# A first pass over the expert keys with tokens as the stationary side, and a second norm shared by three engines

## The diff under test

The new first pass takes four key blocks at once: 128 tokens by 128 features of h are the stationary side, and 512 columns (four blocks of 128 experts) move, so that a loaded piece is a quarter of the features of four blocks (`rows_product`). A sum is spread over four pieces, in two PSUM banks (two tiles of 128 tokens) that alternate with two others. ScalarE does a GELU of 128 x 512 for either bank after every fourth piece. A piece is loaded in runs of 512 elements instead of 2048. The stored table and the indices into it follow the new order.

In the second norm VectorE keeps the multiply by the root, ScalarE scales and shifts the prompt's tokens, GpSimd those of the samples. The first two query blocks run side by side, group by group of four chunks (`first_blocks`), and the last two saves of the residual are issued ahead of the first query loads.

```diff
+            save_x(14)
+            save_x(15)
             sp.wait_ge(prod_made, KC)
             for n in range(3):
                 load_block(a["w_q"][n], n, n)
-            save_x(14)
-            save_x(15)
             sp.dma_start(p_keys, a["keysT"].rearrange("p (c n) -> p c n", n=NK)).then_inc(small_in, 16)
-            for n in range(3, NQ + 2):
+            for n in range(3, NQ):
                 sp.wait_ge(blk_made, n - 2)
-                load_block(a["w_q"][n] if n < NQ else a["peer_ut"][n - NQ], n, n % 3)
-            with sp.Fori(0, (NK - 2) // 3) as i:
-                for k in range(3):
-                    sp.wait_ge(blk_made, i * 3 + (NQ + k))
-                    load_block(a["peer_ut"][i * 3 + (2 + k)], None, (NQ + 2 + k) % 3)
+                load_block(a["w_q"][n], n, n % 3)
+            for n in range(NQ, NB_ROWS):
+                s, q = divmod(n - NQ, 4)
+                sp.wait_ge(blk_made, n - 2)
+                sp.dma_start(blk_raw[n % 3].rearrange("p (i x) -> p i x", i=4),
+                             a["peer_ut"][4 * s:4 * s + 4, :, 512 * q:512 * q + 512].rearrange("i p x -> p i x")
+                             ).then_inc(blk_in[n % 3], 16)
 ...
+            h2c = h2T[:, :].rearrange("p (c t) -> p c t", t=T)
+            mod, sc9 = (x[:, :].rearrange("p (c n) -> p c n", n=NCOND) for x in (modT, scaleg))
+            for g in range(4):
+                cs, wide = slice(4 * g, 4 * g + 4), [P, 4, NSEQ, SLEN]
+                hs = h2c[:, cs, TP:T].rearrange("p c (b t) -> p c b t", t=SLEN)
+                pool.wait_ge(h_made, g + 1)
+                step(pool.tensor_tensor(hs, hs, sc9[:, cs, 1:NCOND].unsqueeze(3).broadcast_to(wide), ALU.mult))
+                pool.tensor_tensor(hs, hs, mod[:, 48 + 4 * g:52 + 4 * g, 1:NCOND].unsqueeze(3).broadcast_to(wide),
+                                   ALU.add).then_inc(h_samples, 1)
 ...
             def normed_high(g):
                 act.wait_ge(h_made, g + 1)
                 for c in range(4 * g, 4 * g + 4):
+                    act.activation(h2c[:, c, 0:TP], h2c[:, c, 0:TP], ACT.Identity, scale=sc9[:, c, 0:1],
+                                   bias=mod[:, 48 + c, 0:1]).then_inc(h_prompt, 1)
+                act.wait_ge(h_samples, g + 1)
+                for c in range(4 * g, 4 * g + 4):
+                    act.wait_ge(h_prompt, c + 1)
                     act.activation(h_part[0][:, c], h2c[:, c], ACT.Copy).then_inc(h_hi_made, 1)
 ...
-                else:
-                    gelu_out(n - 1, k, uses(n - 1), TR if n <= NB_ROWS else TD)
+                elif n > NB_ROWS:
+                    gelu_out(n - 1, k, uses(n - 1), TD)
+                elif (n - NQ) % 4 == 0:
+                    s = (n - NQ) // 4 - 1
+                    act.wait_ge(blk_made, n)
+                    for t in range(2):
+                        b = (2 * s + t) % 3
+                        act.wait_ge(a_saved[b], 16 * (1 + len([x for x in range(2 * s + t) if x % 3 == b])))
+                        ins = act.activation(actv[:, b, 0:512], bank(row_bank(s, t)), ACT.Gelu_apprx_tanh)
+                    ins.then_inc(row_out, 1)
                 if n + 1 < NB_ALL:
                     high(n + 1, (n + 1) % 3, 16 * ((n + 1) // 3 + 1))
                 if n > NB_ROWS:
                     save(n - 1, k, ad[:, n - 1 - NB_ROWS], TD)
-                elif n > NQ:
-                    save(n - 1, k, rd[:, n - 1 - NQ], TR)
+                elif n > NQ and (n - NQ) % 4 == 0:
+                    act.wait_ge(row_out, s + 1)
+                    for t in range(2):
+                        b = (2 * s + t) % 3
+                        act.dma_start(rd[t, :, 512 * s:512 * s + 512], actv[:, b, 0:512]).then_inc(a_saved[b], 16)
 ...
+            normed_high(0)
+            high(1, 1, 16)
+            for g in range(1, 4):
                 normed_high(g)
-            high(1, 1, 16)
-            with act.Fori(0, NQ // 3) as i:
+            high(2, 2, 16)
+            query_out(0, 0)
+            for n in (1, 2):
+                query_out(n, n)
+                high(n + 2, (n + 2) % 3, 32)
+            with act.Fori(0, 4) as i:
                 for k in range(3):
-                    query_out(i * 3 + k, k)
-                    high(None, (k + 2) % 3, i * 16 + 16 * ((k + 2) // 3 + 1))
+                    query_out(i * 3 + (k + 3), k)
+                    high(None, (k + 2) % 3, i * 16 + 16 * ((k + 5) // 3 + 1))
 ...
             def normed(g):
                 cs = slice(4 * g, 4 * g + 4)
-                step(tt(h2c[:, cs], xres[:, cs], rstd[:, :].unsqueeze(1).broadcast_to([P, 4, T]), ALU.mult))
-                hs = h2c[:, cs, TP:T].rearrange("p c (b t) -> p c b t", t=SLEN)
-                wide = [P, 4, NSEQ, SLEN]
-                step(tt(hs, hs, sc9[:, cs, 1:NCOND].unsqueeze(3).broadcast_to(wide), ALU.mult))
-                step(tt(hs, hs, mod[:, 48 + 4 * g:52 + 4 * g, 1:NCOND].unsqueeze(3).broadcast_to(wide), ALU.add))
-                for c in range(4 * g, 4 * g + 4):
-                    ins = ts(h2c[:, c, 0:TP], h2c[:, c, 0:TP], sc9[:, c, 0:1], mod[:, 48 + c, 0:1], ALU.mult, ALU.add)
-                ins.then_inc(h_made, 1)
-                dve.wait_ge(h_made, g + 1)
+                tt(h2c[:, cs], xres[:, cs], rstd[:, :].unsqueeze(1).broadcast_to([P, 4, T]), ALU.mult).then_inc(h_made, 1)
 ...
                 normed_low(g - 1)
+                if g == 1:
+                    low(1, 1)
             dve.sem_inc(norm_made, 1)
             normed_low(3)
-            low(1, 1)
 ...
-                step(stt(a_f, p_sel[:, 1], float(NK), p_sel[:, 0], ALU.mult, ALU.add))
-                step(ts(a_f, a_f, float(TR), tcol[:, n - 3:n - 2], ALU.mult, ALU.add))
+                step(ts(a_f, e_f, 1.0, tcol[:, n - 3:n - 2], ALU.mult, ALU.add))
 ...
-            def rows_blocks(n0, n1):
-                assert (n1 - n0) % 3 == 0
-                with pe.Fori(0, (n1 - n0) // 3) as i:
-                    for k in range(3):
-                        block_product(i * 3 + (n0 + k), (n0 + k) % 3, (ROW_COLS,))
+            def rows_product(n):
+
+                s, q = divmod(n - NQ, 4)
+                pe.wait_ge(blk_lo_made, n + 1)
+                if q == 0 and s >= 2:
+                    pe.wait_ge(row_out, s - 1)
+                hi, lo = (x[n % 3][:, :].rearrange("p (i c e) -> p c i e", i=4, c=4) for x in (blk_hi, blk_lo))
+                for t in range(2):
+                    out = bank(row_bank(s, t)).rearrange("p (i e) -> p i e", i=4)
+                    tok = slice(TD + P * t, TD + P * t + P)
+                    for c in range(4):
+                        first, last = q == 0 and c == 0, q == 3 and c == 3
+                        mm(out, h_part[0][:, 4 * q + c, tok], hi[:, c], start=first, stop=False)
+                        mm(out, h_part[1][:, 4 * q + c, tok], hi[:, c], start=False, stop=False)
+                        ins = mm(out, h_part[0][:, 4 * q + c, tok], lo[:, c], start=False, stop=last)
+                ins.then_inc(blk_made, 1)
 ...
-            query_block(0, 0)
-            with pe.Fori(0, NQ // 3) as i:
+            def first_blocks():
+
+                for g in range(4):
+                    for n in range(2):
+                        if g == 0:
+                            pe.wait_ge(blk_lo_made, n + 1)
+                            pe.wait_ge(blk_out, n + 1)
+                        hi, lo = (x[n][:, :].rearrange("p (c n) -> p c n", n=P) for x in (blk_hi, blk_lo))
+                        for c in range(4 * g, 4 * g + 4):
+                            pe.wait_ge(h_lo_made, c + 1)
+                            for x, cols in enumerate((ROW_COLS, DENSE_COLS)):
+                                out = bank(2 * n + x, 0, cols.stop - cols.start)
+                                mm(out, hi[:, c], h_part[0][:, c, cols], start=c == 0, stop=False)
+                                mm(out, hi[:, c], h_part[1][:, c, cols], start=False, stop=False)
+                                ins = mm(out, lo[:, c], h_part[0][:, c, cols], start=False, stop=c == KC - 1)
+                        if g == 3:
+                            ins.then_inc(blk_made, 1)
+
+            first_blocks()
+            query_block(2, 2)
+            scores(0, 0)
+            scores(1, 1)
+            query_block(3, 0)
+            scores(2, 2)
+            with pe.Fori(0, 4) as i:
                 for k in range(3):
-                    query_block(i * 3 + (k + 1), (k + 1) % 3)
-                    scores(i * 3 + k, k)
-            block_product(NQ, NQ % 3, (ROW_COLS,))
+                    query_block(i * 3 + (k + 4), (k + 1) % 3)
+                    scores(i * 3 + (k + 3), k)
+            rows_product(NQ)
             scores(NQ - 1, (NQ - 1) % 3)
-            block_product(NQ + 1, (NQ + 1) % 3, (ROW_COLS,))
-            n0 = NQ + 2
-            for t in range(3):
-                rows_blocks(n0, turn_at(t))
-                turn_selection(t)
-                n0 = turn_at(t)
-            rows_blocks(n0, NB_ROWS)
```

(93 more changed lines are left out.)

2 lines of the change are left out of this document (1 added, 1 removed).

## The program it belongs to

```python
h = _rms(x, norm_gain[1]) * (1.0 + sc2[:, None]) + sh2[:, None]
x = x + (g2[:, None] * _peer(h, peer_wq, peer_keys, peer_u, peer_v)).astype(x.dtype)
...
# _peer, for a block xb of tokens: 8 heads, 128 x 128 product keys, 16384 experts, top 16
q = (xb @ w_q).reshape(PEER_BLOCK, PEER_HEADS, 2, PEER_DQ // 2)
scores = jnp.einsum('bhsd,hskd->bhsk', q, sub_keys).astype(jnp.float32)
sv, si = lax.top_k(scores, PEER_TOPK)
...
gate = jax.nn.softmax(top_v, axis=-1)
u_sel = jnp.take(u_tab, eidx, axis=0)
act = jax.nn.gelu(jnp.einsum('bhkd,bd->bhk', u_sel, xb))
v_sel = jnp.take(v_tab, eidx, axis=0)
return jnp.einsum('bhk,bhkd->bd', gate * act, v_sel)
```

## Baseline

| | |
|---|---|
| time, median of 3 (lowest, highest) | 4400.42 us (4396.27, 4406.64) |
| the profiled execution: its time, its span | 4412.59 us, 4410.5 us |
| TensorE busy, share of the span | 97% |
| VectorE, ScalarE, GpSimd busy | 64%, 29%, 22% |
| chain that ended last: TensorE's share | 92% |
| idle time ahead of the first matmul line of a block product (L2301) | 42.1 us, of which 31.5 for `h_lo` (L1678) |
| DMA engines' busy share in the slices of the first pass (slices 17 to 22) | 6 tenths, 203 to 206 GB/s |

### Its profile

How to read it: one execution, slowest core, us unless ns; L and a number is a source line. 1 busy time by engine, 2 the same in 40 slices (tenths; PEclk the granted TensorE clock), 3 DMA queues, 4 the chain that set the end, 5 groups by cost and what they waited for, 6 DMA issues and landing times.

```text
span 4410.5 us, 70221 instructions
## 1 busy us (share of the span) xinstructions
PE 4267.8 (97%) x29520; PEld 3945.9 (89%) x29520; DVE 2839.2 (64%) x3887; ACT 1282.3 (29%) x1450; POOL 967.2 (22%) x619
## 2 busy tenths in 40 slices
PE   6999999999999699999999999999999999999997
PEld 3777777776689699999999999999999999999996
DVE  2498211312543424888888588887777788888885
ACT  2000101112221212443444344443333333333332
POOL 1000000001100000000000222228777455545430
PEclk8999999998899899999999999999999999999999
DMA  9111211117842123666666588889999999899984
GB/s 389 46 58 58 71 61 64 41 74 297 333 157 99 73 76 113 203 205 204 206 205 206 203 323 313 317 310 392 386 385 377 339 330 326 317 335 327 333 315 147
DMA packets 255983, 993.97 MB, mean 225 GB/s; under 512 B 43720, under 2 KB 129416, under 8 KB 177208
## 3 DMA queue, kind: packets, MB, share of 16 engines
q1 hardware_dynamic: 159576, 652.83, 41.6%
q0 software_dynamic: 48320, 279.88, 16.5%
q10 hardware_dynamic: 47904, 58.74, 3.6%
HBM read 917.71 MB, written 73.64 MB: 225 GB/s over the span
## 4 chain that ended last, share of the span: by engine, by line
PE 92%; DMA 4%; DVE 3%; ACT 1%; issue 1%; SPq 0%; POOL 0%; DVEq 0%; ACTq 0%; POOLq 0%
PE PS L2301 13%; PE PS L2302 13%; PE PS L2303 13%; PE PS L2174 13%; PE PS L2390 6%; PE PS L2392 6%; PE PS L2391 6%; PE PS L2177 5%; PE PS L1937 2%; PE PS L2364 2%; PE PS L2280 2%; PE PS L2281 2%; PE PS L2282 2%; DMA arena<-in_w_ada 1%; DMA arena<-in_peer_v 1%; DMA arena<-in_peer_ut 1%
## 5 line engine op out<-in xcount | busy, mean ns | idle before, releaser
L2301 PE MATMUL PS<-h_hi,blk_hi 128*128 128x256 f32 (+1 forms) x4608 | 1378.1, 299 | 42.1 <-DVE h_lo L1678 31.5
L2302 PE MATMUL PS<-h_lo,blk_hi 128*128 128x256 f32 (+1 forms) x4608 | 1368.2, 297 | 2.8 <-issue 2.8
L2303 PE MATMUL PS<-h_hi,blk_lo 128*128 128x256 f32 (+1 forms) x4608 | 1367.7, 297 | 0.9 <-issue 0.9
L2301 PEld LDWEIGHTS PS<-h_hi,blk_hi 128*128 128x128 f32 x4608 | 878.6, 191 | 45.7 <-issue 23.5
L2302 PEld LDWEIGHTS PS<-h_lo,blk_hi 128*128 128x128 f32 x4608 | 879.4, 191 | 3.5 <-issue 3.4
L2303 PEld LDWEIGHTS PS<-h_hi,blk_lo 128*128 128x128 f32 x4608 | 878.8, 191 | 1.5 <-issue 1.5
L1684 DVE TENSOR_TENSOR blk_lo<-arena,blk_hi 128x2048 fp32r<-128x2048 f32 x272 | 623.3, 2292 | 269.1 <-ACT blk_hi L1067 252.3
L781 POOL DMA_INDIRECT arena<-in_peer_v,attw x256 | 480.0, 1875 | 830.6 <-DVE arena L1800 740.6
L2390 PE MATMUL PS<-co_hi,ev_hi 128*128 128x320 f32 x2048 | 635.3, 310 | 7.1 <-DVE ev_lo L1834 3.7
L2391 PE MATMUL PS<-co_lo,ev_hi 128*128 128x320 f32 x2048 | 634.6, 310 | 0.0
L2392 PE MATMUL PS<-co_hi,ev_lo 128*128 128x320 f32 x2048 | 634.4, 310 | 0.0
(11 more groups left out here) (443 smaller groups left out, 4610.9 us busy)
## 6 DMA issues: line engine op xcount, KB each, us to landing
arena<-in_peer_ut SPq DMA_DIRECT2D x256, 1024.0 KB
arena<-in_peer_v SPq DMA_DIRECT2D x256, 512.0 KB
arena<-in_w_ada SPq DMA_DIRECT2D x38, 2048.0 KB, 11.4
arena<-in_w_f SPq DMA_DIRECT2D x17, 2048.0 KB, 8.0
activation_scratch<-arena ACTq DMA_DIRECT2D x128, 160.0 KB
gate_scratch<-arena ACTq DMA_DIRECT2D x10, 2048.0 KB, 14.2
arena<-activation_scratch SPq DMA_DIRECT2D x32, 640.0 KB
arena<-gate_scratch SPq DMA_DIRECT2D x32, 640.0 KB
```

Source lines behind the costliest of these rows:

```text
L2301: mm(out, hi[:, c], h_part[0][:, c, cols], start=c == 0, stop=False)
L2302: mm(out, hi[:, c], h_part[1][:, c, cols], start=False, stop=False)
L2303: ins = mm(out, lo[:, c], h_part[0][:, c, cols], start=False, stop=c == KC - 1)
```

## A guess before measuring

The prediction took TensorE to bound the kernel where the change acts, but for one hole, at the second norm; 33 us from the first pass and 17 from the norm sum to 50 us, giving 4350 us, range 4325 to 4388.

## Timing with the edit

The edit saved 0.61% of the run time.

The changed kernel takes 4369.74 us, the median of five runs (4366.72 to 4378.53), beside 4396.27 us before (five runs, 4395.78 to 4406.64). The ratio is 0.9939, with a 95% interval of 0.9923 to 0.9954: faster by 26.5 us, about half of what was forecast.

What follows compares the result with a forecast made beforehand.

Steps and rivals of the forecast that it cites:

- A fixed cost per matmul: First pass over the expert keys: 0.013 us fixed per matmul, so 3072 pairs merged into 512-column matmuls save 41 us.
- How much of the 41 us arrives, 33: First pass over the expert keys: VectorE's needs and wider GELUs on ScalarE leave 33 us of the 41 us saving.
- Pieces in 2 KB runs as the way to a slower kernel: First pass: key loads needing more DMA time, 6.4 us a block, grow it by 82 us, to about 4465; slower 0.06.
- The norm, 17 us: Second norm and first query blocks: last lower half near 1483 us instead of 1495.4; 17 us counted of up to 26.
- All on the path, and later passes unchanged: Whole kernel: the 50 us sum is all on the path; passes after keep their work, with TensorE full.

## Looking back

### Why half of the forecast gain came

**The main cause.** The kernel became 26.5 us faster where 50 were forecast, because the new first pass, which could have been 41 us shorter by its matmuls, was only 8.5 us shorter. A piece of keys is loaded, then ScalarE makes its upper half and VectorE its lower half, and TensorE waited about 32 us more than before for lower halves. Most of that, some 20 us, comes from the two stores of a group's GELU results: they were issued about 1.1 us after the two GELUs began, beside a load in flight. That load then took 5.9 us and the next one 7.1 us, in the median, where the other two of the group took 5.1. With the same two stores held back by 1.9 us and nothing else changed, these loads took 5.2 us each, the pass fell from 741.5 to 721.9 us and the kernel from 4369.7 to 4351.1 us (from 0.9939 to 0.9889 of the kernel before). With the stores two pieces apart the pass took 720.5 us, and with the upper half taken ahead of the GELUs, which moves the stores back too, 717.4 us.

Why a late load costs time: the ring has three buffers, so load, upper half and lower half of a piece must fit in the time of two pieces, 10.9 us now and 11.5 before. A load of 5.1 us leaves room (5.1 + 1.9 + 2.3 = 9.3 us), one of 7.1 does not (11.3).

**A fixed cost per matmul: right.** The forecast read a fixed 0.013 us per matmul out of the spacing at 256 and 320 columns, 0.120 and 0.147 us, and expected 0.227 us at 512. The trace shows three such matmuls in 0.68 us, 0.227 each. The Trainium skill's page "TensorE: Matmul & The Clock Gate", section "Wait — 56ns, not 53.3ns?", gives the columns over 2.4 GHz plus a fixed 2.5 ns for back-to-back matmuls; by that figure the estimate would be 3072 x 2.5 ns, or 8 us, in place of 41. Here the spacing at 256, 320 and 512 columns puts the fixed part at 13 ns for these operands, so the measurement decides.

**How much of the 41 us arrives, 33: wrong.** This is the step that failed: 8.5 us arrived in the traces (8 to 16 by all the runs). The forecast allowed 8 us for VectorE's splits beside the top-k selection and for the wider GELUs on ScalarE. The selection costs nothing that shows: with half of it left out, 95 us less work on VectorE, the pass took 745.3 us. The place of the GELUs ahead of a split may cost the 4.5 us between holding the stores back alone (721.9 us) and taking the split ahead of the GELUs (717.4), but that is less than the pass differs by between profiles. The stores did not appear in the sum at all. The kernel before stored 128 KB after each block, and its upper halves waited for TensorE's results, not for loads; the new one stores 512 KB after four pieces, and ScalarE waits over 300 us in the pass for loads. That the time still fell in the forecast's range, 4325 to 4388 us, is owed to the width of the range and to the norm, not to this step.

**Pieces in 2 KB runs as the way to a slower kernel: it did not happen.** With runs of 8 KB the pass took 747.1 us and the kernel 4374.5.

**The norm, 17 us: near it in sum, by luck in part.** Norm and query blocks are 16.4 us shorter by the traces; with the old norm put back the kernel took 4384.6 us, which by the ratios to the kernel before costs 11 us. The forecast had the last lower half end near 1483 us, 12.4 us sooner than before. It ended at 1486.6, 8.8 us sooner, and of these 3.5 were in no term of the sum: the first multiply began that much earlier, 1.95 us of it since it no longer waited for the saves of the residual. From that multiply to the last lower half it took 34.9 us before and 29.6 now, not 22.5. ScalarE needed 5.3 us a group (2.93 + 2.40) and not 4.7, and waited 2.66 us in the first group for GpSimd, whose first two steps took 2.61 and 2.83 us where later ones take 0.63 to 1.09. The other way, the forecast took 9 us off (17 of up to 26, a bound that no row shows) for work at the low clock. TensorE's wait for lower halves of h fell by 16.0 us, from 31.5 to 15.5, and the stretch by 16.4, so the clock took nothing off that shows; from 1475 to 1500 us it was 1.00 where it had been 0.67.

**All on the path, and later passes unchanged: right.** What the two stages lost came off the time: 24.9 us in the traces, 26.5 in the medians. The passes behind are 19.0 us shorter in the traces, as much as the two profiled executions lie off their medians (16.3 and 3.0 us).

What stays open: why the DMA engines move fewer bytes just after stores that are issued beside a load. The mean of 0.64 busy says little here: in the group shown they were 0.88 busy at 274 GB/s, and in the same stretch with the stores held back 1.06 at 410. The Trainium skill's page "DMA: Bandwidth & Descriptors", section "Queues, rings and completion order", says that SyncE's and ScalarE's queues have one ring each on each of the same 16 engines, and that an engine takes turns between them packet by packet. The traces agree as far as stores on the one queue do delay loads on the other; the taking of turns they don't show. About 8 us above matmuls and edges are left even in the fastest variant (717.4 - 696.3 - 12.7 = 8.4), and were not traced further.

### What to carry to other kernels

When a stage's limiting engine gets faster, work out again the time that its buffer ring allows, and put every transfer that shares the DMA engines into it, stores included, with the moment at which each is issued; a mean share of 0.64 says nothing about a transfer that must land in time. Merging four small stores into a burst changes nothing in bytes, and here, at the moment at which they were issued, it cost about half of the 41 us that the faster matmuls could have saved. Holding a store back until the load in flight has got on is a two-line trial, worth 19.6 us of the pass here.

### What was not expected of the hardware

GpSimd's multiply of 128 x 256 took 2.61 us while VectorE's instructions with two inputs ran beside it, and 0.63 us at 1465.15, when VectorE was idle. The first ended at 1462.28, 0.5 us after VectorE's split (1459.51 + 2.28 = 1461.79), and the add behind it at 1465.19, 0.5 us after VectorE's multiply (1461.71 + 2.99 = 1464.70), which itself took 2.99 us instead of 2.56. The Trainium skill's page "SBUF — State Buffer", section "Who interferes with whom", says that a VectorE instruction with two SBUF inputs contends with a GpSimd one that reads SBUF, and calls the port pair that they share an exclusive lock. The trace agrees: each of the two steps ends 0.5 us after a VectorE instruction, about as long as the 0.63 us that one takes alone.

And the second surprise was that issuing the same two stores 1.9 us later makes the loads around them land sooner (7.1 us becomes 5.2 for the latest), enough for 19.6 us over 32 groups.
